# Pooling mixer of a two-layer decoder step: three chunks instead of four, a new order of its products, and sums of squares by TensorE

## The chip, the cores and the metric

One core of one Trainium2 chip runs the whole step as one program. The metric is the device time of one execution in microseconds (us). The engines are TensorE (PE in the profile; its weight loads are PEld), VectorE (DVE), ScalarE (ACT), GpSimd (POOL) and the sync engine (SP), which only issues transfers here.

## What is computed

Layer 0 is attention and a SwiGLU FFN, layer 1 a causal pooling mixer and a second SwiGLU FFN, over 1024 prompt positions and 64 sample positions (1088 columns) of width 1024. The change touches layer 1 between the two FFNs:

```python
xn = rms_norm(h, ln_mix[1])
# four channel groups of 256, windows w = 2, 4, 8, 16
#   mean_w(xn) over the last w positions, minus xn of the position itself
#   times pool_w[g] (256 x 256), all groups concatenated, times pool_scale
h = h + pool_mix(xn)
h = h + swiglu(rms_norm(h, ln_ffn[1]), w_gate[1], w_up[1], w_down[1])
```

The means over positions are products with small banded matrices; the sample rows take their earlier positions from state_pool.

## The kernel before, in words

The kernel is written by hand, engine by engine: each engine runs one fixed list of instructions, in order, and semaphores say what each waits for. Nothing is reordered or planned, so the order of the lists is the schedule.

The residual x lies with channels on partitions, 8 blocks (k) of 128 channels by 1088 columns. Every full-precision product is made of three products of operands split in a high and a low part: ScalarE copies the high part, VectorE subtracts it for the low part. The FFN is a Strassen-like scheme with seven products per unit (V11, V2, V1, V3, V21, V22, V4 are the seven operands made of the four quarters of a normed block, q = 0 to 6 their products). Units 0 and 1 use the first and the second half of the columns ("norm block" 0 and 1), unit 0 with 544 columns up to 544, unit 1 with the rest, and the same seven weight parts (`wc`), which ScalarE (`set_high`, L1546) and VectorE (`set_low`, L2006) prepare.

Between the FFNs:

- Transposes and norm by rows. `turn_rows(i)` (L2595, its products are L2602) transposes a row block i of 128 positions (block 8 is the 64 sample rows) into PSUM banks 0 and 1 or 2 and 3 in turn. ScalarE squares it (`row_square`, L1663) and takes the root, VectorE inverts (`row_invert`, L2159), ScalarE scales it into `yt` (`row_scale`, L1672), GpSimd multiplies the gain. The transposes of block i wait for the scale of block i - 2.
- Means. `band(c, k)` (L2624) makes the means of chunk c and channel block k in bank 4 + k % 4: per row block one 128-wide product (L2646) and one 16-wide (L2647); row block 0 has its own two (L2643, L2644), the sample block two with 64 columns (L2640, L2641). ScalarE copies the high part (`pooled_high`, L1723), VectorE makes the low part (`pooled_low`, L2238).
- Projection. `pool_group(c, kt)` (L2650, its products are L2325) runs six products into the same four banks, 4 + kt % 4. VectorE adds the result, scaled, to x (`pool_add`, L2036).
- Norm of the second FFN. ScalarE squares x (`chunk_square`, L1660), VectorE adds the eight squares of a chunk (`chunk_fold`, L1957), TensorE sums them over the partitions with a matrix of ones (`chunk_sum`, L2382), ScalarE takes the root (L1649), VectorE the reciprocal (`chunk_recip`, L1964). Then VectorE forms quarters (`norm_quarter`, L1976, four instructions), differences (`norm_sum`, L1985 to L1996), and low parts (`norm_low`, L2004).

Chunks are column ranges of x: 384, 256, 256 and 192 columns (row blocks 0 to 2, 3 and 4, 5 and 6, 7 and 8). TensorE runs means and projection of a chunk, then those of the next; the sum of a chunk's squares comes after the fourth block of means of the next. The two norm blocks of the FFN begin while the last chunks are still in work: VectorE interleaves the parts of norm block 0 with the additions of chunks 2 and 3; norm block 1 follows inside FFN unit 0. The first weights of the FFN load when 24 groups are done, x is stored (`x_kept`) when all additions are done.

Of the kernel before, what the change touches and what calls it, by code (L numbers as in the profile page):

```python
# [32 lines left out]
CH = {1: ((0, 272), (272, 272), (544, 272), (816, 272)), 3: ((0, 384), (384, 256), (640, 256), (896, 192))}  # L33
ROWS = ((0, 3), (3, 5), (5, 7), (7, 9))
NC = 4
CW = 384
# [73 lines left out]
def build_step(nc, d):  # L110

    st = ExitStack()
    with st:
# [280 lines left out]
        POOL_A = ADD0[3]  # L394

# [202 lines left out]
        def chunk_sum_bank(c):  # L598
            return 4 if c == NC - 1 else c

# [436 lines left out]
        def _(sp):  # L1037
# [123 lines left out]
            def set_load(layer, w):  # L1161

                if w == 0:
                    sp.wait_ge(group_done, ADD0[1 + 2 * layer] + 24)
# [23 lines left out]
            def ffn_sp(layer):  # L1188

                set_load(layer, 0)  # L1190
                sp.wait_ge(group_added, ADD_PER * (layer + 1))
# [28 lines left out]
        def _(pool):  # L1220
# [61 lines left out]
            def set_sum(layer, w, q):  # L1282
# [3 lines left out]
                if q in (3, 5):  # L1286
                    if w:
                        pool.wait_ge(part_done, done(layer, set_end(w - 1), q))
                    elif layer:
                        pool.wait_ge(band_done, ADD_PER)  # L1290
                    else:
                        pool.wait_ge(group_done, ADD_PER - 4 if q == 3 else ADD_PER - 2)
# [84 lines left out]
        def _(act):  # L1377
# [168 lines left out]
            def set_high(layer, w, q):  # L1546
# [3 lines left out]
                elif layer:  # L1550
                    act.wait_ge(band_done, ADD_PER)
# [110 lines left out]

            def row_square(i):  # L1663
# [62 lines left out]
            for k in range(KD):  # L1726
                pooled_high(0, k)
                if k % 2:
                    row_square(4 + k // 2)
                    row_scale(4 + k // 2)  # L1730
                if k == 3:
                    hi(POOL_U, 0, wpool)
            row_square(8)
            row_scale(8)
            for k in range(KD):
                chunk_square(3, 0, k)
            for k in range(KD):
                pooled_high(1, k)
            chunk_root(3, 0)
            for k in range(KD):  # L1740
                chunk_square(3, 1, k)
            for k in range(KD):
                pooled_high(2, k)
                if k == 4:
                    chunk_root(3, 1)
                if k == 5:
                    norm_high(1, 0, V11)
            for k in range(KD):
                chunk_square(3, 2, k)
                if k == 4:  # L1750
                    norm_high(1, 0, V1)
                if k == 6:
                    norm_high(1, 0, V22)
            for k in range(KD):
                pooled_high(3, k)
                if k == 4:
                    chunk_root(3, 2)
                if k == 6:
                    norm_high(1, 0, V21)
            set_high(1, 0, 0)  # L1760
            norm_high(1, 0, V2)
            for k in range(KD):
                chunk_square(3, 3, k)
                if k == 2:
                    set_high(1, 0, 1)
                    set_high(1, 0, 2)
                if k == 3:
                    norm_high(1, 0, V3)
                if k == 4:
                    norm_high(1, 0, V4)  # L1770
# [942 lines left out]
```

## Time and profile before

| | us |
|---|---|
| median of 3 runs | 2505.83 (2500.18 to 2505.84) |
| the profiled execution, its own time | 2498.2 |
| span of the profiled execution (first to last instruction) | 2496.2 |
| TensorE busy in the span | 2337.5 (94%) |
| VectorE busy | 1657.0 (66%) |
| ScalarE busy | 942.5 (38%) |

The page says that TensorE is the busiest engine and that its products of the FFN (L2584) make up half of the chain that ended last. Shares over the span mix stages with different limits, so the views to read are those of the stage: busy time by stretches with the granted clock (1.00 is 2.4 GHz, 0.50 is 1.2 GHz), the chain of waits, and the instructions in order of time. Matmuls overlap in the array, so the time that one product costs is read from the starts of successive ones, not from its own duration.

### The profile page before, as it was taken

How to read it: one execution, taken by the hardware profiler on the slowest of the kernel's cores; microseconds unless marked ns; L12 is line 12 of the kernel's file. 1: busy time of each engine (PE TensorE's matmuls, PEld its weight loads, DVE VectorE, ACT ScalarE, POOL GpSimd, SP SyncE). 2: the span in 40 equal slices, each digit the busy share in tenths (PEclk: the TensorE clock that was granted, in tenths of full speed). 3: DMA queues.
4: the chain of work that ended last, by engine and by line, in shares of the span. 5: the costliest groups of instructions: out<-in, count | busy, mean ns of one | idle time of the engine just before them, and what ended most of it. 6: DMA issues, size and time to landing. Idle time of an engine off the chain costs nothing.

```text
span 2496.2 us, 47458 instructions
## 1 busy us (share of the span) xinstructions
PE 2337.5 (94%) x18133; PEld 2151.1 (86%) x18133; DVE 1657.0 (66%) x3482; ACT 942.5 (38%) x2058; POOL 800.8 (32%) x815
## 2 busy tenths in 40 slices
PE   7999998888889979999999899988899999989997
PEld 6778876645568979999999899978899999989997
DVE  4312046555675497878787788748878777778867
ACT  5221133355674243434343222254434343432224
POOL 0020100045433014444443332650344343433335
PEclk9999999999998989999999999987899999999999
DMA  4322379964563023434345765312233434385742
GB/s 168 110 80 77 116 274 403 386 200 127 168 202 102 18 89 114 177 114 176 115 172 187 292 236 208 114 29 89 83 146 138 153 126 165 114 329 203 276 140 106
DMA packets 175088, 406.98 MB, mean 163 GB/s; under 512 B 9507, under 2 KB 111220, under 8 KB 165915
## 3 DMA queue, kind: packets, MB, share of 16 engines
q1 hardware_dynamic: 135283, 191.66, 22.4%
q10 hardware_dynamic: 33792, 164.90, 16.7%
q0 software_dynamic: 5808, 47.64, 5.5%
q8 instruction: 135, 2.21, 0.4%
q14 instruction: 70, 0.57, 0.1%
HBM read 299.37 MB, written 138.31 MB: 175 GB/s over the span
## 4 chain that ended last, share of the span: by engine, by line
PE 77%; DVE 7%; issue 5%; DMA 3%; ACT 3%; POOL 3%; SPq 2%; ACTq 0%; DVEq 0%; POOLq 0%
PE ps L2584 51%; PE ps L2325 13%; PE ps L2359 2%; PE ps L972 2%; PE ps L956 2%; PE ps L991 1%; DMA kraw<-cache_win_k_a 1%; PE ps L2414 1%; SPq L1082 1%; POOL wsum L1307 1%; POOL x L1328 1%; DMA wraw<-w_out 1%; DVE wc L2009 1%; ACT sm L860 1%; POOL wcf L1307 1%
## 5 line engine op out<-in xcount | busy, mean ns | idle before, releaser
L2584 PE MATMUL ps<-xnr,wc 128*128 128x272 f32 x6336 | 845.3, 292 | 38.4 <-issue 17.9
L2584 PEld LDWEIGHTS ps<-xnr,wc 128*128 128x128 f32 x6336 | 824.9, 192 | 41.6 <-issue 23.8
L2584 PE MATMUL ps<-x2b,wc 128*128 128x272 f32 x2376 | 317.2, 290 | 8.7 <-DVE x L2108 5.2
L2584 PE MATMUL ps<-x2a,wc 128*128 128x272 f32 x2376 | 316.8, 290 | 7.1 <-DVE ot L2054 2.8
L2584 PEld LDWEIGHTS ps<-x2b,wc 128*128 128x128 f32 x2376 | 306.2, 190 | 12.2 <-DVE x L2108 5.3
L2584 PEld LDWEIGHTS ps<-x2a,wc 128*128 128x128 f32 x2376 | 305.8, 189 | 10.2 <-issue 6.8
L2325 PE MATMUL ps<-wp,xn 128*128 128x512 f32 (+1 forms) x1080 | 245.4, 389 | 0.0
L2325 PEld LDWEIGHTS ps<-wp,xn 128*128 128x128 f32 (+1 forms) x1080 | 196.3, 182 | 48.9
L1307 POOL TENSOR_TENSOR wsum<-wr 128x512 f32<-128x512 f32 (+2 forms) x87 | 102.5, 1178 | 405.3 <-DMA wr<-w_up 170.1
L2009 DVE TENSOR_TENSOR wc<-wr,wc 128x512 fp32r<-128x512 f32 (+2 forms) x261 | 208.1, 797 | 5.3 <-ACT wc L1560 5.0
L1269 POOL TENSOR_TENSOR sm<-sm,pstat 128x128 f32<-128x128 f32 (+7 forms) x96 | 108.8, 1147 | 317.3 <-DVE pstat L733 317.3
L1307 POOL TENSOR_TENSOR wcf<-wr 128x512 f32<-128x512 f32 (+2 forms) x87 | 92.6, 1064 | 364.3 <-PE ps L2584 356.8
L1560 ACT ACTIVATE wc<-wr 128x512 fp32r<-128x512 f32 (+2 forms) x261 | 137.0, 526 | 178.8 <-PE ps L2584 167.6
L2108 DVE TENSOR_TENSOR x<-ps,x 128x272 f32<-128x272 f32 x400 | 172.8, 436 | 46.3 <-PE ps L2584 43.8
L1560 ACT ACTIVATE wc<-wcf 128x512 fp32r<-128x512 f32 (+2 forms) x176 | 95.1, 540 | 235.5 <-POOL wcf L1307 223.1
L2018 DVE TENSOR_TENSOR stg<-stgf,stg 128x272 fp32r<-128x272 f32 x280 | 153.0, 590 | 0.0
L2009 DVE TENSOR_TENSOR wc<-wsum,wc 128x512 fp32r<-128x512 f32 (+2 forms) x176 | 146.1, 830 | 9.4 <-ACT wc L1560 9.4
L1307 POOL TENSOR_TENSOR wcf<-wr,wsum 128x512 f32<-128x512 f32 (+2 forms) x87 | 96.0, 1103 | 108.0 <-PE ps L2584 104.8
L2009 DVE TENSOR_TENSOR wc<-wcf,wc 128x512 fp32r<-128x512 f32 (+2 forms) x176 | 126.1, 717 | 4.6 <-ACT wc L1560 4.4
L1560 ACT ACTIVATE wc<-wsum 128x512 fp32r<-128x512 f32 (+2 forms) x176 | 92.7, 536 | 73.8 <-PE ps L2584 63.4
L1586 ACT ACTIVATE ot<-ps 128x272 f32<-128x272 f32 x88 | 33.8, 384 | 223.6 <-PE ps L2584 212.9
L956 PE MATMUL ps<-qk 64*128 64x512 f32 (+3 forms) x384 | 84.1, 529 | 32.7 <-DVE pstat L719 31.7
(277 smaller groups left out, 3298.8 us busy)
## 6 DMA issues: line engine op xcount, KB each, us to landing
hidden<-stg ACTq DMA_DIRECT2D x40, 1904.0 KB, 6.6
xnr<-hidden ACTq DMA_DIRECT2D x40, 1088.0 KB, 9.6
wr<-w_up SPq DMA_DIRECT2D x22, 1024.0 KB, 5.4
wr<-w_gate SPq DMA_DIRECT2D x21, 1024.0 KB, 5.5
kraw<-cache_win_k_a SPq DMA_DIRECT2D x8, 2048.0 KB, 14.8
vraw<-cache_win_v_a SPq DMA_DIRECT2D x8, 2048.0 KB, 11.7
kraw<-cache_k_b SPq DMA_DIRECT2D x64, 256.0 KB, 5.7
vraw<-cache_v_b SPq DMA_DIRECT2D x64, 256.0 KB, 11.1
```

Source lines behind the costliest of these rows:

```text
L956: q_ = mm(ps[:, score_bank(i, s) + c0 // 512, 0:w], qk[rows, pair % 2, 0, i * P:(i + 1) * P], qk[rows, pair % 2, 1, c0:c0 + w], start=True ...
L972: q_ = pe.transpose(ps[:, 4 + t % 2, (k - k0) * P:(k - k0 + 1) * P], sm[:, u % 4, s, k * P:(k + 1) * P], ident[:])
L1269: pool.tensor_tensor(buf, buf, pstat[:, u % 4, s, 3:4].to_broadcast([P, n]), ALU.mult).then_inc(probs_ready, 1)
L1307: pool.tensor_tensor(dst, a, b, op).then_inc(set_sums, 1)
L1560: act.activation(set_cols(w, wc[:, q, 0]), set_source(layer, w, q), ACT.Copy).then_inc(set_hi, 1)
L1586: act.activation(ot[:, SAVED], ps[:, bank_at(u, 0), 0:BL], ACT.Copy).then_inc(parts_act, 1)
L2009: tt(set_cols(w, wc[:, q, 1]), set_source(layer, w, q), set_cols(w, wc[:, q, 0]).bitcast(F32), ALU.subtract).then_inc(set_lo, 1)
L2018: tt(hidden_place(b, tp, q, 1), hidden_plain(b, tp, q), hidden_place(b, tp, q, 0).bitcast(F32), ALU.subtract).then_inc(hidden_lo, 1)
L2108: tt(dst, src, dst, ALU.add).then_inc(parts_dve, 1)
L2325: r = mm(out, w(a), m(b_), start=(i == 0 and q_ == 0), stop=(i == n - 1 and q_ == 2))
L2359: r = mm(ps[0:n, proj_bank(i)], xn[:, k, a, i * P:i * P + n], wp[:, 0, b_, k], start=(k == 0 and q_ == 0), stop=(k == KD - 1 and q_ == 2))
L2584: r = mm(out, wc[:, q, a, kt * P:(kt + 1) * P], slot(moving_at(u, kt), q, b_), start=(q < 4 and kt == 0 and i == 0), stop=(kt == n - 1 and ...
```

## The change

- Three chunks: 384, 256 and 448 columns (row blocks 0 to 2, 3 and 4, 5 to 8).
- TensorE: the means of chunk 1 come ahead of the projection of chunk 0; the projection has banks 0, 1 and 2 of its own (`pool_bank`), the sums of squares banks 3 and 4. Each of the eight squares of a chunk is summed by TensorE with the matrix of ones, accumulating in PSUM (`square_sum`): those of chunk 0 between the groups of chunk 1, those of chunk 1 between the means of chunk 2, those of chunk 2 between and behind the groups of chunk 2. The VectorE additions of squares and the single sums of a chunk go.
- ScalarE: the scale of a row block comes one step later; the squares have two buffers, each freed by TensorE's sum.
- VectorE: all means' low parts of chunks 0 and 1 come ahead of the additions; the parts of norm block 0 that stood between the additions of chunk 3 now come behind the additions of chunk 2, and the reciprocal of the last chunk behind them instead of inside FFN unit 0.
- The load of the first FFN weights waits for 8 groups instead of 24; waits are counted anew.

```diff
-CH = {1: (...), 3: ((0, 384), (384, 256), (640, 256), (896, 192))}
-ROWS = ((0, 3), (3, 5), (5, 7), (7, 9))
+CH = {1: (...), 3: ((0, 384), (384, 256), (640, 448))}
+ROWS = ((0, 3), (3, 5), (5, 9))
+        def pool_bank(c, k):
+            return (KD * c + k) % 3
+        def pool_sum_bank(c):
+            return 4 if c == 2 else 3
...
 # ScalarE
+            def pool_root(c):
+                c0, cn = CH[3][c]
+                act.wait_ge(squares_summed, RT0[3] + c + 1)
+                act.activation(prstd[:, c0:c0 + cn], ps[:, pool_sum_bank(c), 0:cn], ACT.Sqrt, ...).then_inc(roots_ready, 1)
+            def pool_square(c, k):
+                c0, cn = CH[3][c]
+                act.wait_ge(group_added, POOL_A + KD * c + k + 1)
+                if k >= 2:
+                    act.wait_ge(squares_added, FD0[3] + 7 * c + k - 1)
+                elif c and k == 0:
+                    act.wait_ge(squares_added, FD0[3] + 7 * c)
+                elif c:
+                    act.wait_ge(squares_summed, RT0[3] + c)
+                act.activation(psq[:, k % 2, 0:cn], x[:, k, c0:c0 + cn], ACT.Square).then_inc(squares_ready, 1)
...
                 pooled_high(0, k)
                 if k % 2:
                     row_square(4 + k // 2)
-                    row_scale(4 + k // 2)
-                if k == 3:
+                    if k > 1:
+                        row_scale(3 + k // 2)
+                if k == 5:
                     hi(POOL_U, 0, wpool)
             row_square(8)
+            row_scale(7)
             row_scale(8)
             for k in range(KD):
-                chunk_square(3, 0, k)
+                pooled_high(1, k)
             for k in range(KD):
-                pooled_high(1, k)
-            chunk_root(3, 0)
-            for k in range(KD):
-                chunk_square(3, 1, k)
+                pool_square(0, k)
+            pool_root(0)
             for k in range(KD):
                 pooled_high(2, k)
...
+                pool_square(1, k)
+            pool_root(1)
+            norm_high(1, 0, V11)
+            for k in range(KD):
+                pool_square(2, k)
+                if k == 3:
+                    norm_high(1, 0, V1)
                 if k == 5:
+                    norm_high(1, 0, V22)
+                    set_high(1, 0, 0)
+            pool_root(2)
+            set_high(1, 0, 1)
+            norm_high(1, 0, V21)
...
 # VectorE
             row_invert(8)
             for k in range(KD):
                 pooled_low(1, k)
+            for c in range(2):
+                for k in range(KD):
+                    pool_add(c, k)
             for k in range(KD):
                 pooled_low(2, k)
+                if k == 2:
+                    chunk_recip(3, 0)
+                if k == 4:
                     norm_quarter(1, 0, 0, 0)
+            chunk_recip(3, 1)
             for k in range(KD):
                 pool_add(2, k)
+                if k == 1:
+                    norm_quarter(1, 0, 0, 1)
+                if k == 3:
                     norm_sum(1, 0, V1)
+                if k == 5:
                     norm_quarter(1, 0, 1, 1)
+            norm_sum(1, 0, V2)
             norm_low(1, 0, V11)
+            set_low(1, 0, 0)
+            norm_quarter(1, 0, 1, 0)
+            norm_sum(1, 0, V3)
+            norm_sum(1, 0, V4)
+            for q in range(1, PARTS):
                 norm_low(1, 0, NORM_LO[q])
                 set_low(1, 0, q)
+            chunk_recip(3, 2)
             ffn_dve(1)
...
 # TensorE
+            def square_sum(c, k):
+                pe.wait_ge(squares_ready, SQ0[3] + KD * c + k + 1)
+                if k == 0 and c == 1:
+                    pe.wait_ge(roots_ready, RT0[3] + 1)
+                if k == 0 and c == 2:
+                    pe.wait_ge(pooled_lo, POOL_N)
+                cn = CH[3][c][1]
+                mm(ps[:, pool_sum_bank(c), 0:cn], ones[:], psq[:, k % 2, 0:cn], start=k == 0,
+                   stop=k == KD - 1).then_inc(squares_summed if k == KD - 1 else squares_added, 1)
...
-            for c in range(NC):
-                if c:
-                    for k in range(KD):
-                        band(c, k)
-                        if k == 3:
-                            pe.wait_ge(rows_scaled, 9)
-                            chunk_sum(3, c - 1)
-                for kt in range(KD):
-                    pool_group(c, kt)
+            for k in range(KD):
+                band(1, k)
+            for kt in range(KD):
+                pool_group(0, kt)
+            for kt in range(KD):
+                pool_group(1, kt)
+                square_sum(0, kt)
+            for k in range(KD):
+                band(2, k)
+                square_sum(1, k)
+            for kt in range(KD):
+                pool_group(2, kt)
+                if kt >= 3:
+                    square_sum(2, kt - 3)
+            for k in range(5, KD):
+                square_sum(2, k)
             ffn(1)
```

## Rows read from the trace of the kernel before

**Rows 1.** Busy by stretches: length, PE, PEld, DVE, ACT, POOL, clock, DMA, GB/s.

```profile
1740.00:1760.00 20.00, 12.24 (x81) 11.64 (x80) 18.30 (x30) 6.09 (x8) 0.00 (x0) 0.84 0.42 165
...
1800.00:1900.00 100.00, 100.00 (x798) 100.00 (x797) 79.29 (x139) 40.10 (x95) 40.74 (x37) 1.00 0.45 171
```

**Rows 2.** Chain of waits: start, duration, what.

```profile
1734.38 0.42 DVE x L2036
...
1765.39 34.69 PE ps L2584 x251
```

**Rows 3.** TensorE in order of time: start, duration, line, shape, idle before.

```profile
1662.76 1.89 PE L2602 MATMUL ps<-ident,x 128*64 128x128 f32 x8 [3.09 <-ACT yt L1676]
1664.30 9.31 PE L2325 MATMUL ps<-xn,wpool 128*128 128x384 f32 x48
```

**Rows 4.** TensorE in order of time, chunks 1 and 2, full clock.

```profile
1677.38 0.89 PE L2382 MATMUL ps<-prstd,ones 128*128 128x384 f32 x2 [0.17 <-DVE prstd L1957]
1678.10 0.38 PE L2646 MATMUL ps<-bands,yt 128*128 128x128 f32 x2
...
1685.67 3.11 PE L2325 MATMUL ps<-xn,wpool 128*128 128x256 f32 x24 [0.97 <-DVE x L2036]
...
1691.67 0.47 PE L2646 MATMUL ps<-bands,yt 128*128 128x128 f32 x2
...
1692.11 0.68 PE L2382 MATMUL ps<-prstd,ones 128*128 128x256 f32 x2
1692.63 0.38 PE L2646 MATMUL ps<-bands,yt 128*128 128x128 f32 x2
```

**Rows 5.** TensorE in order of time, means of chunk 3.

```profile
1705.73 0.49 PE L2646 MATMUL ps<-bands,yt 128*128 128x128 f32 x2 [1.08 <-DVE x L2036]
...
1711.15 1.22 PE L2382 MATMUL ps<-prstd,ones 128*128 128x256 f32 x2
1712.16 0.63 PE L2646 MATMUL ps<-bands,yt 128*128 128x128 f32 x2
...
1712.88 0.67 PE L2640 MATMUL ps<-bands,stin 120*128 120x64 f32 x2
...
1714.09 0.79 PE L2646 MATMUL ps<-bands,yt 128*128 128x128 f32 x2
```

**Rows 6.** ScalarE in order of time, row block 4.

```profile
1649.58 1.02 ACT L1667 ACTIVATE yt<-ps 128x1024 f32<-128x1024 f32 x1
...
1651.24 1.11 ACT L1676 ACTIVATE yt<-ps,ytstat 128x1024 f32<-128x1024 f32 x1 [0.23 <-DVE ytstat L2163]
```

**Rows 7.** ScalarE in order of time, copies of means and a square.

```profile
1657.56 0.86 ACT L1723 ACTIVATE xn<-ps 128x384 fp32r<-128x384 f32 x2
...
1687.26 0.42 ACT L1660 ACTIVATE psq<-x 128x256 f32<-128x256 f32 x1 [0.49 <-DVE x L2036]
...
1692.30 0.38 ACT L1723 ACTIVATE xn<-ps 128x256 fp32r<-128x256 f32 x1 [0.51 <-PE ps L2647]
```

**Rows 8.** Busy by stretches of 2 us, columns as in rows 1.

```profile
1704.00:1706.00 2.00, 0.92 (x7) 0.71 (x7) 2.00 (x7) 1.04 (x2) 0.00 (x0) 1.00 0.40 92
...
1718.00:1720.00 2.00, 2.00 (x9) 1.76 (x9) 0.36 (x1) 1.33 (x2) 0.00 (x0) 0.50 0.00 0
...
1726.00:1728.00 2.00, 2.00 (x14) 2.00 (x14) 2.00 (x4) 1.61 (x4) 0.00 (x0) 0.69 0.00 0
```

**Rows 9.** VectorE in order of time, behind the last addition.

```profile
1735.50 0.69 DVE L2009 TENSOR_TENSOR wc<-wcf,wc 128x512 fp32r<-128x512 f32 x1
1736.10 1.28 DVE L2004 TENSOR_TENSOR x2a<-x2fa,x2a 128x1088 fp32r<-128x1088 f32 x1
1737.30 0.69 DVE L2009 TENSOR_TENSOR wc<-wr,wc 128x512 fp32r<-128x512 f32 x1
...
1741.51 1.74 DVE L1976 SCALAR_TENSOR_TENSOR xnrf<-x,gains,prstd 128x272 f32<-128x272 f32 x4
...
1743.52 1.34 DVE L1964 RECIPROCAL prstd<-prstd 128x192 f32<-128x192 f32 x1
```

More of the change, by code:

```diff
@@ L1289, in set_sum @@
                     elif layer:
-                        pool.wait_ge(band_done, ADD_PER)
+                        pool.wait_ge(band_done, POOL_N)
                     else:
@@ L1754, in _ @@
[L1754 to L1760, printed above, removed]
-            norm_high(1, 0, V2)
[L1762 to L1766, printed above, removed]
-                if k == 3:
-                    norm_high(1, 0, V3)
-                if k == 4:
-                    norm_high(1, 0, V4)
-                if k == 5:
-                    set_high(1, 0, 3)
-                    set_high(1, 0, 4)
@@ L1777, in _ @@
+            norm_high(1, 0, V2)
+            set_high(1, 0, 2)
+            norm_high(1, 0, V3)
+            set_high(1, 0, 3)
+            norm_high(1, 0, V4)
+            for q in range(4, PARTS):
+                set_high(1, 0, q)
             ffn_act(1)
@@ L2026, in _, with add @@
             head_recip(dve, 1)
-            def add(a, idx, k, c, scale=None):
+            def add(a, bank, k, c, scale=None):
                 c0, cn = CH[1 if scale is None else 3][c]
@@ L2033, in add @@
                 if scale is None:
-                    tt(dst, ps[:, 4 + idx % 4, 0:cn], dst, ALU.add).then_inc(group_added, 1)
+                    tt(dst, ps[:, bank, 0:cn], dst, ALU.add).then_inc(group_added, 1)
                 else:
-                    stt(dst, ps[:, 4 + idx % 4, 0:cn], scale, dst, ALU.mult, ALU.add).then_inc(group_added, 1)
+                    stt(dst, ps[:, bank, 0:cn], scale, dst, ALU.mult, ALU.add).then_inc(group_added, 1)
             def part_out(layer, u, name):
@@ L2178, in _ @@
                 c, k = divmod(idx, KD)
-                add(idx, idx, k, c)
+                add(idx, 4 + idx % 4, k, c)
                 if idx == 1:
@@ L2240, in pool_add @@
             def pool_add(c, k):
-                add(POOL_A + KD * c + k, KD * c + k, k, c, gains[:, 40 + k:41 + k])
+                add(POOL_A + KD * c + k, pool_bank(c, k), k, c, gains[:, 40 + k:41 + k])
             for k in range(KD):
@@ L2306, in _ @@
-            chunk_fold(3, 3, 7)
-            set_low(1, 0, 3)
-            for q in range(4, PARTS):
+            set_low(1, 0, 0)
[3 more added lines that the diff above has]
+            for q in range(1, PARTS):
                 norm_low(1, 0, NORM_LO[q])
                 set_low(1, 0, q)
+            chunk_recip(3, 2)
             ffn_dve(1)
@@ L2561, in unit @@
                         pe.wait_ge(set_lo, PARTS * set_number(layer, w) + q + 1)
+                    if layer and u == 0 and q < 3:
+                        pe.wait_ge(group_added, ADD_END[1] - 2 + q)
                     if u < 2:
@@ L2586, in unit @@
                     r.then_inc(part_done, 1)
-                    if u == 0 and q == 0:
-                        chunk_sum(1 + 2 * layer, NC - 1)
+                    if layer == 0 and u == 0 and q == 0:
+                        chunk_sum(1, NC - 1)
             def x_final(layer, i):
```

103 lines of the change are left out of this document (24 added, 79 removed).

## The prediction, made before the changed kernel was timed

> All times are microseconds from the start of the span unless they are called durations; "full" and "half" clock are the granted 2.4 and 1.2 GHz of TensorE.
>
> **What bounds the kernel now.** I read the busy time by stretches first. From 1800 on TensorE is busy 100.00 of 100 at full clock, and so the end moves only with the moment at which this dense run begins. Before it lies the stage of the change: between 1740 and 1760 TensorE works 12.24 of 20 while VectorE works 18.30 [rows 1]. The chain of waits gives the two marks that I use: the last addition of the pooling mixer (VectorE, 1734.38, done at 1734.8), and 1765.39, where 251 products of the second FFN follow without a break [rows 2]. That is the fourth of the seven products of FFN unit 1. So the question is how far the change moves the last addition, and how much VectorE work then lies between it and that product. Before, that tail is 1765.4 - 1734.8 = 30.6.
>
> **Prices.** At full clock one block of means (a 128-wide and a 16-wide product) takes 1691.67 to 1692.11 = 0.44, a sum over 256 columns with the matrix of ones 0.52 (to 1692.63), one over 384 columns 0.72 (1677.38 to 1678.10). By the slope 448 columns would take 0.82; the ends are 0.72 and 0.52 x 448/256 = 0.91. Four projection groups of 256 columns take 3.11, that is 0.78 each; eight of 384 take 9.31 with a little half clock in it [rows 3, 4]. No row has 448 columns: 0.78 x 448/256 = 1.36 and 9.31/8 x 448/384 = 1.36 agree. At half clock a sum of 256 takes 1.01 (1711.15 to 1712.16), a block of means 0.72 (1712.16 to 1712.88), 0.87 where it follows the sample block (I take 0.8), and the sample block 1.21 (to 1714.09) [rows 5]. At full clock I put that block at 0.7, a little over half of 1.21.
>
> **Part 1, the start.** Row block 4 is now scaled behind two further copies of means and the square of row block 5, and so on for each block. Before, block 4 is squared from 1649.58 and scaled from 1651.24, and its scale takes 1.11 [rows 6]; the transposes of block 8, waiting for ScalarE 3.09, begin at 1662.76 and the groups of chunk 0 at 1664.30 [rows 3]. After, two copies (0.86 for two, [rows 7]) and a square with its root (some 1.4 of the 1.66 between those two starts, the rest being a wait that the delay hides) stand in front: the scale of block 4 begins near 1654.5, and the transposes of block 6, which need its bank, at 1655.6. Between two sets of transposes there then lie one set (1.0 to 1.1), three blocks of means (1.3), a copy, a square and a scale (0.4 + 1.4 + 1.0) and some 0.2 of signals, 5.4 together: block 7 at 1661.0, block 8 at 1666.4, its end at 1667.9. At half clock transposes and means take 1.9 more a round, and the end is 1672. I take 1670.0, for the idle TensorE gaps here (1.8 twice, 3.1 once) are like the 3.09 before, behind which the clock was at half. The later splitting of the pool weights into their two parts hides in this.
>
> **Part 2, means of chunk 1 ahead of the projection.** 16 blocks: 7.0 at full clock, and 0.4 of wait, since the fifth needs the copy behind the scale of block 8. At half clock 16 x 0.8 = 12.8, in which that wait is hidden. After such gaps they begin at half clock, and nothing but blocks of means runs there, which did not lift it before (busy 2.00 of 2.00 at 0.50 in [rows 8]): 1682.8. Then the eight groups of chunk 0, which lift the clock: 9.3, and 1.5 for its late rise: 1693.6. TensorE loses its wait for additions, for three banks of their own serve groups of 1.16 each, and an addition takes 0.42 at 192 columns [rows 2] and surely under 0.9 at 384.
>
> **Part 3, squares summed by TensorE, chunk 0.** Eight times a group and a sum, 8 x (0.78 + 0.72) = 12.0, dense: 1705.6. What is removed is 28 VectorE additions of squares and four single sums; VectorE waits for TensorE from here, so its saving is worth nothing until the tail.
>
> **Part 4, the third stretch.** Here the step that decides: TensorE runs means(2, k), then sum(1, k); ScalarE runs copy(2, k), then square(1, k). Sum k needs square k, which stands behind copy k, which needs means k. So TensorE waits in each of the eight steps for a copy and a square: 0.19 from the end of the means to the copy (1692.11 to 1692.30), a copy of 448 columns (two of 384 take 0.86, so about 0.45 until the next begins; ends 0.38 and 0.38 x 448/256 = 0.67), a square of 0.42 [rows 7], and a signal back of about 0.1 (ends 0 and 0.2). That is 1.18, ends 1.0 and 1.5. A step at full clock is 3 x 0.44 + 0.7 + 1.18 + 0.52 = 3.72, eight are 29.8. At half clock it is 3 x 0.8 + 1.21 + 1.18 + 1.01 = 5.80, eight are 46.4.
> Which clock? Before, TensorE waited 1.08 inside the means with the sample block [rows 5]; it was busy 0.92 of the 2.00 up to 1706, still at full clock, and then fell to half; it stayed there, busy 2.00 of 2.00 with means, past 1718, and came back only between 1726 and 1728 in the projection [rows 8]. The new stretch has the same work and a gap of 1.18 in every step, so I take the fall, after about 5 us at full clock (1.3 steps), and no rise before the groups of chunk 2: 5.0 + 6.7 x 5.80 = 43.9, to 1749.5.
> The Trainium skill ("TensorE: Matmul & The Clock Gate", "Why this matters for your kernels") warns of single idle gaps well longer than these between bursts; by that rule the clock holds and the stretch costs 29.8. The trace differs where one gap of 1.08 was the longest before a fall, so I follow the row.
>
> **Part 5, chunk 2.** Three groups start at once, four come with a sum of 0.82 each, then the eighth and its addition: 3 x 1.36 + 4 x 2.18 + 1.36 + 0.8 = 15.0. The reciprocal of chunk 1 hides behind the first three. Coming from half clock I add 2.5: the last addition is done at 1767.0, which is 32.2 later than 1734.8.
>
> **Part 6, the tail on VectorE.** Before, 6.7 of it lie between the last addition and the first piece of the second norm block (1741.51). After, VectorE does there: three differences, the first low part and a weight part, a quarter (1.65), then six pairs. A pair takes 1735.50 to 1737.30 = 1.80, of which 1.20 are the norm part [rows 9]. So 4 x 1.20 + 0.60 + 1.65 + 6 x 1.80 = 17.85, or 11.1 more: before, it was interleaved with the additions of chunk 3. Then the reciprocal of the last chunk, 448 columns instead of 192 (1.34): 1.34 x 448/192 = 3.1, or 1.8 more. The rest is as before. Tail +12.9. The sums of squares still left at the last addition hide under it (four at 0.82, against 17.85), as do ScalarE's high parts of the same pieces, each of which it begins ahead of VectorE's low part, and the store of x.
>
> **Sum.** 32.2 + 12.9 = +45.1. Against the profiled execution, 2498.2 (span 2496.2 and 2.0 around it), this is 2543.3; that execution is 7.6 under the median 2505.83 and 2.0 under the fastest of the runs shown, so a median like the one before would read up to 2551. I keep 2543.
>
> **Rivals.**
> - Only the third stretch falls: 1667.9 + 7.4 + 9.3 + 12.0 + 43.9 + 17.5 = 1758.0, +23.2 + 12.9 = +36.1, 2534. For it: transposes lift the clock between the gaps. Against: pure means do not.
> - Only the start is at half clock: 1693.6 + 12.0 + 29.8 + 15.0 = 1750.4, +28.5, 2527.
> - The clock holds throughout: 1667.9 + 7.4 + 9.3 + 12.0 + 29.8 + 15.0 = 1741.4, +6.6 + 12.9 = +19.5, 2518. For it: means without gaps ran at full clock before 1696. The page's rule named above gives this one.
> - Not slower: ScalarE keeps ahead, so that neither the late scales nor the copy and square stop TensorE. Then 1664.3 + 7.0 + 9.3 + 12.0 + 8 x 2.54 + 15.0 = 1727.9, which is 6.9 earlier, and with the tail +6.0: 2504, within what can be told from no change (0.3%, 7.5). It decides only if all but 1.5 of the 13.5 us of ScalarE waits vanish; the order of the instructions speaks against it. Faster would need the tail of part 6 to hide as well.
>
> **How the numbers follow.** Both fall 0.55, only the third stretch 0.18, only the start 0.09, clock holds 0.12, ScalarE ahead 0.05, later than the range 0.01. Low end: start only, 2526.7, with waits of 1.0 instead of 1.18 (1.4) and a start 4 earlier: 2521. High end: 2543.3 + 2.4 (waits of 1.5) + 2.6 (all eight steps at half clock) + 2.2 (start at 1672) + 7.6 (the median's offset) = 2558. Outside lie 0.18. Slower 0.95, within 0.3% 0.04, faster 0.01.
>
> **What would show it.** In the profile after: the transposes of block 8 past 1666; a wait of TensorE for ScalarE of 1.0 to 1.5 before each of the eight sums of chunk 1; a granted clock of 0.5 over most of that stretch; the last pooling addition near 1767; 17.9 from it to the reciprocal of 448 columns; the dense run from about 1810. Wrong would be the stretch at clock 1.0 (minus 14), sums that do not wait, or norm parts done before the last addition.

## The result, and the profile after

The changed kernel takes 2538.35 us (median of 4 executions, 2533.53 to 2539.36), the kernel before beside it 2503.40 (4 executions, 2500.18 to 2505.84). The ratio is 1.0137 with a 95% interval of 1.0117 to 1.0157, so the change makes the kernel 35.0 slower. The prediction was 2543.3 with a range of 2521 to 2558. The profiled execution of after took 2533.53 (span 2531.1, that of before 2496.2, so 34.9 more).

The first product of the means comes at slightly different moments in each execution, because of scatter in stages ahead of the change. I therefore measure the stage from that product to the fourth product of FFN unit 1, the mark of [rows 2]. Before, these are the first line below and 1765.39: 122.85.

```profile
1642.54 0.58 PE L2643 MATMUL ps<-bands,yt 128*128 128x16 f32 x2 [5.04 <-POOL yt L1335]
```

After, TensorE in order of time (start, duration, line, shape, count, idle time before it and what ended it):

```profile
1644.15 0.58 PE L2625 MATMUL ps<-bands,yt 128*128 128x16 f32 x2 [5.04 <-POOL yt L1343]
...
1646.69 1.95 PE L2586 MATMUL ps<-ident,x 128*128 128x128 f32 x8
...
1670.90 1.89 PE L2586 MATMUL ps<-ident,x 128*64 128x128 f32 x8 [3.00 <-ACT yt L1703]
1672.58 0.64 PE L2628 MATMUL ps<-bands,yt 128*128 128x128 f32 x2
...
1680.63 9.28 PE L2309 MATMUL ps<-xn,wpool 128*128 128x384 f32 x54
...
1699.87 0.38 PE L2628 MATMUL ps<-bands,yt 128*128 128x128 f32 x2
...
1702.84 0.70 PE L2654 MATMUL ps<-psq,ones 128*128 128x256 f32 x2 [0.94 <-ACT psq L1688]
...
1740.64 1.22 PE L2654 MATMUL ps<-psq,ones 128*128 128x256 f32 x2 [0.94 <-ACT psq L1688]
1741.30 7.25 PE L2309 MATMUL ps<-xn,wpool 128*128 128x448 f32 x24
...
1800.88 3.06 PE L2568 MATMUL ps<-xnr,wc 128*128 128x272 f32 x12 [1.73 <-DVE xnr L2018]
```

The stage is 1800.88 - 1644.15 = 156.73, or 33.9 more. The rows give its pieces: transposes and first means up to the means of chunk 1 (1672.58), those means (8.05), the projection of chunks 0 and 1 (from 1680.63, 19.2), the third stretch with means of chunk 2 and sums of chunk 1 (1699.87 to 1741.30, 41.4), and chunk 2. The row of 54 products holds the eight groups of chunk 0 and the first of chunk 1. The line to look at is the sum: it waits 0.94 for ScalarE in every one of the eight steps. The table of waits of this stage says the same, and also that the additions of the pooling mixer no longer hold TensorE (columns: who waited for whom, total, times, longest):

```profile
PE ps L2654 <- ACT psq L1688: 7.5, 8, 0.9
...
PE ps L2586 <- ACT yt L1703: 6.3, 3, 3.0
```

By stretches (columns as in rows 1), the granted clock falls from 1.00 to 0.50 within the second step and stays there until the projection of chunk 2. These are the lines that answer to [rows 8]; ahead of them stand one of the start, behind the first late scale, and two of the means of chunk 1:

```profile
1658.00:1660.00 2.00, 2.00 (x12) 2.00 (x11) 0.02 (x1) 0.00 (x0) 1.48 (x1) 0.50 0.00 0
...
1672.00:1674.00 2.00, 2.00 (x12) 1.93 (x10) 0.00 (x0) 1.14 (x3) 1.18 (x1) 0.50 0.00 0
1674.00:1676.00 2.00, 2.00 (x20) 2.00 (x19) 0.15 (x1) 2.00 (x3) 0.66 (x1) 0.98 0.03 8
...
1702.00:1704.00 2.00, 1.16 (x8) 1.11 (x9) 0.62 (x1) 0.79 (x2) 0.00 (x0) 1.00 0.03 8
1704.00:1706.00 2.00, 1.78 (x12) 1.47 (x11) 0.00 (x0) 0.18 (x1) 0.00 (x0) 0.70 0.00 0
1706.00:1708.00 2.00, 1.28 (x4) 1.11 (x5) 0.62 (x1) 0.66 (x2) 0.00 (x0) 0.50 0.00 0
...
1744.00:1746.00 2.00, 2.00 (x8) 1.76 (x7) 0.82 (x2) 0.58 (x1) 0.00 (x0) 0.56 0.00 0
1746.00:1748.00 2.00, 2.00 (x12) 1.86 (x11) 1.83 (x4) 0.58 (x1) 0.00 (x0) 1.00 0.00 0
```

And VectorE behind the last addition, which answers to [rows 9]:

```profile
1756.43 0.68 DVE L2050 SCALAR_TENSOR_TENSOR x<-ps,gains,x 128x448 f32<-128x448 f32 x1 [0.99 <-PE ps L2309]
1757.03 1.28 DVE L2006 TENSOR_TENSOR xnrf<-x2fa,xnrf 128x1088 f32<-128x1088 f32 x1
...
1775.03 2.94 DVE L1978 RECIPROCAL prstd<-prstd 128x448 f32<-128x448 f32 x1
```

From the end of the last addition (1757.11) VectorE works 17.9 without a pause before the reciprocal begins, and 43.77 pass until the fourth product of unit 1; before it was 30.6. The 33.9 thus split into 20.7 up to the last addition and 13.2 behind it.

### The profile page after: what moved, and what is told of

The parts are those of the page before. It is cut to its first block, busy times and chain, and to the rows that moved or that the text cites. A ratio compares the mean times of both kernels' runs of the same rounds, so it can differ in the third digit from the quotient of the medians.

```text
span 2531.1 us, 47348 instructions
## 1 busy us (share of the span) xinstructions
PE 2359.5 (93%) x18125; PEld 2164.3 (86%) x18125; DVE 1643.4 (65%) x3437; ACT 938.3 (37%) x2041; POOL 798.3 (32%) x815
## 4 chain that ended last, share of the span: by engine, by line
PE 77%; DVE 6%; issue 5%; DMA 3%; ACT 3%; POOL 3%; SPq 2%; ACTq 0%; DVEq 0%; POOLq 0%
PE ps L2568 51%; PE ps L2309 14%; PE ps L2343 2%; DMA kraw<-cache_win_k_a 2%; PE ps L980 2%; PE ps L964 2%; PE ps L999 1%; SPq L1090 1%; PE ps L2398 1%; POOL wsum L1315 1%; DVE wc L2023 1%; PE ps L2628 1%; POOL x L1336 1%; PE ps L2654 1%; ACT sm L868 1%
## 5 line engine op out<-in xcount | busy, mean ns | idle before, releaser
L2568 PE MATMUL ps<-x2a,wc 128*128 128x272 f32 x2376 | 320.3, 292 | 14.4 <-DVE ot L2068 10.8
L2122 DVE TENSOR_TENSOR x<-ps,x 128x272 f32<-128x272 f32 x400 | 172.5, 435 | 45.9 <-PE ps L2568 43.5
## 6 DMA issues: line engine op xcount, KB each, us to landing
kraw<-cache_win_k_a SPq DMA_DIRECT2D x8, 2048.0 KB, 14.5
```

Source lines behind the costliest of these rows:

```text
L2122: tt(dst, src, dst, ALU.add).then_inc(parts_dve, 1)
L2568: r = mm(out, wc[:, q, a, kt * P:(kt + 1) * P], slot(moving_at(u, kt), q, b_), start=(q < 4 and kt == 0 and i == 0), stop=(kt == n - 1 and ...
```

## The experiments

Each kernel is the changed one with the edit shown, unless its paragraph says otherwise. Medians are compared with executions of the kernel before on the same chip; "stage" is always first means to fourth product of unit 1, read from the kernel's own trace (before 122.85, after 156.73). Where kernels timed on different chips are set against each other, the ratios and the stages say more than the medians.

**The squares ahead of the copies.** ScalarE begins two squares ahead, so that a square never stands behind the copy of the same step.

```diff
+            pool_square(1, 0)
+            pool_square(1, 1)
             for k in range(KD):
                 pooled_high(2, k)
-                pool_square(1, k)
+                if k < KD - 2:
+                    pool_square(1, k + 2)
```

> The changed kernel, with one thing undone: ScalarE makes the first two squares of chunk 1 ahead of the third stretch and from then on square k + 2 behind copy k, so that a sum never waits for the copy of its own step. My theory (waits first, and the clock falls because of them): the waits of 0.94 before the eight sums go, the stretch that took 41.4 us keeps full clock and takes 8 x (2.02 + 0.52) = 20.3 to 22, and the time falls by some 20 us, to about 2518. Rival (the clock falls because of the means with the sample block, with or without waits): the stretch stays at half clock and costs 8 x (3.6 + 1.0) = 37, so only 4 to 5 us go, to about 2534. Third possibility, that VectorE sets the end of the stage whatever TensorE does: under 2 us.

2512.89 (10 executions), ratio to before 1.0047 (1.0030 to 1.0065), so some 23 of the 35 come back (25 by the medians, 23.3 in the stage) because ScalarE's squares run two steps ahead. Two of the sums of chunk 1 in its order of TensorE, and then the stretch (columns as in rows 1):

```profile
1700.72 0.70 PE L2657 MATMUL ps<-psq,ones 128*128 128x256 f32 x2
...
1703.22 0.70 PE L2657 MATMUL ps<-psq,ones 128*128 128x256 f32 x2
```

```profile
1700.00:1720.00 20.00, 20.00 (x142) 18.42 (x141) 9.44 (x14) 8.06 (x17) 1.64 (x2) 1.00 0.00 1
```

No sum waits, the steps are 2.50 apart instead of 5.65, and the clock is 1.00. The stage is 133.45. Its last addition (done at 1732.46, the first means at 1642.77) comes 2.6 earlier in the stage than before, and yet the kernel is 10 slower: what is left is the tail, 43.8 against 30.6.

**Filler in the wait.** ScalarE's order stays as in the change; TensorE runs six unread products between the means and the waiting sum.

```diff
             for k in range(KD):
                 band(2, k)
+                if k == 0:
+                    pe.wait_ge(group_added, POOL_A + 2 * KD)
+                product(ps[:, 1, 0:256], [(lambda a: wpool[:, a, 0:P], lambda a: wpool[:, a, 256:512])] * 2)
                 square_sum(1, k)
```

> The changed kernel, with work added: in each of the eight steps of the third stretch TensorE runs six further products of 256 columns, whose result nobody reads, between the means and the waiting sum. The order on ScalarE, and so the wait for the copy and the square, is untouched. If the clock falls because TensorE pauses, the added 0.74 a step keep it up: a step takes about 3.5 (as the first one does) instead of 5.65, the stretch 28 instead of 41.4, and the time falls by some 13 us, to about 2525, by adding work. If the fall comes from the kind of means, it falls all the same, the products take 1.3 at half clock, the stretch 43 to 44, the time 2540.

2520.37 (7 executions), ratio 1.0072 (1.0049 to 1.0095): work was added, and the time fell by 18 (15.2 in the stage, 141.53). Its order of TensorE shows a filler and the sum behind it, and the next sum; below is the stretch:

```profile
1702.48 0.97 PE L2309 MATMUL ps<-wpool 128*128 128x256 f32 x6
1703.49 0.70 PE L2654 MATMUL ps<-psq,ones 128*128 128x256 f32 x2
...
1707.00 0.70 PE L2654 MATMUL ps<-psq,ones 128*128 128x256 f32 x2
```

```profile
1700.00:1728.00 28.00, 27.77 (x193) 24.44 (x191) 9.25 (x14) 7.38 (x17) 0.82 (x1) 1.00 0.00 1
```

Means, sample products, copies and squares are the same as after, a step is as long as after's first one (3.51), and the clock stays at 1.00. The run before it kept the clock without any added product. So it is TensorE's pauses, and not the kind of its products there, that cost the clock: the lockstep alone makes 28 of that stretch, the clock the other 13, and some 2 more behind it, since chunk 2 begins at full clock (1728.39 to 1742.29, 13.9, instead of 15.8).

**The scales as before.** Each row block's scale stands right behind its square again.

```diff
-                    if k > 1:
-                        row_scale(3 + k // 2)
+                    row_scale(4 + k // 2)
...
-            row_scale(7)
```

> The changed kernel, with the scale of a row block put back right behind its square. My theory (part 1 of the prediction): the transposes of block 8 begin 6.5 us earlier, at the 20.2 us behind the first means that the kernel before shows instead of 26.8, and all that follows moves with them: about 2532. Rival: the means of chunk 1 wait for the copies behind the last scale anyway, so that no more than 2 us come through: 2536 to 2538.

2526.67 (4 executions, 2524.65 to 2540.24), ratio 1.0115 (1.0063 to 1.0168). The stage is 149.93, so 6.8 shorter: as much as expected (6.5), but for another reason than the one I gave. Its order of TensorE, at the transposes of blocks 4 and 8 and in the third stretch, and then the stretch of the means of chunk 1:

```profile
1648.31 1.95 PE L2584 MATMUL ps<-ident,x 128*128 128x128 f32 x8
...
1662.83 1.04 PE L2584 MATMUL ps<-ident,x 128*64 128x128 f32 x8
1667.32 0.80 PE L2626 MATMUL ps<-bands,yt 128*128 128x128 f32 x2 [3.44 <-DVE wpool L809]
...
1714.60 0.70 PE L2652 MATMUL ps<-psq,ones 128*128 128x256 f32 x2 [0.94 <-ACT psq L1688]
...
1718.14 1.22 PE L2652 MATMUL ps<-psq,ones 128*128 128x256 f32 x2 [0.94 <-ACT psq L1688]
```

```profile
1667.00:1681.00 14.00, 13.68 (x65) 13.69 (x65) 4.24 (x12) 5.96 (x12) 9.19 (x11) 0.50 0.15 24
```

The transposes of block 8 do come 14.5 behind those of block 4 instead of 24.2. But TensorE then waits 3.44 for the split of the pool weights, which the late scales had covered, and runs the means of chunk 1 at half clock (13.7 instead of 8.05): the projection starts only 1.3 earlier in the stage, and itself takes 0.9 longer. What is gained comes from the third stretch, which is 6.8 shorter, for the same waits of 0.94 this time cost the clock only after the fourth step instead of within the second. When it falls differs from trace to trace; that it falls does not.

**A longer tail.** Four more VectorE subtractions over 1088 columns ahead of the last reciprocal.

```diff
+            dve.wait_ge(group_added, ADD_END[1])
+            for n in range(4):
+                tt(ot[:, STAGE:STAGE + 4], x[:, 0:4, 0:BL], x[:, 4:8, 0:BL], ALU.subtract).then_inc(extra, 1)
+                dve.wait_ge(extra, n + 1)
             chunk_recip(3, 2)
```

> The changed kernel, with four further VectorE subtractions of 1088 columns (1.2 us each) between the last weight part and the reciprocal of 448 columns, into space that is free then. My theory (part 6): VectorE alone sets the time from the last addition to the fourth product of FFN unit 1, so this distance, 43.8 before this edit, grows by 4.8 to 5.2, and the time with it, to about 2543. Rival: TensorE's own work or ScalarE's high parts set it: under 1.5 us more.

The added work in VectorE's order of time, then the fourth product of unit 1 in TensorE's:

```profile
1777.40 5.26 DVE L2297 TENSOR_TENSOR ot<-x 128x1088 f32<-128x1088 f32 x4
```

```profile
1808.57 2.43 PE L2573 MATMUL ps<-xnr,wc 128*128 128x272 f32 x12 [2.06 <-DVE xnr L2019]
```

The last addition was done at 1759.47 and the fourth product began at 1808.57: 49.1 instead of 43.77, 5.3 for 5.26 of work. Nothing covers VectorE there. The median, 2539.80 (4 executions, ratio 1.0155, 1.0110 to 1.0199), moved by 1.5 only; its interval is 22 wide and can't settle 5, so this verdict rests on the trace.

**Chunks 0 and 1 folded by VectorE.** Their squares are added by VectorE as before, with one sum over the partitions per chunk, and ScalarE makes these squares ahead of the third stretch; chunk 2 stays with TensorE. TensorE's order:

```diff
             for kt in range(KD):
                 pool_group(1, kt)
-                square_sum(0, kt)
+                if kt == 4:
+                    single_sum(0)
             for k in range(KD):
                 band(2, k)
-                square_sum(1, k)
+                if k == 1:
+                    single_sum(1)
```

> The squares of chunks 0 and 1 are folded by VectorE again and summed over the partitions by one product per chunk; those of chunk 2 stay on TensorE, and everything else is as in the kernel after. My theory is that the squares are the one thing of the change that ties TensorE to ScalarE in the third stretch, so that the eight waits of 0.94 and the fall of the clock go with them, and that the sixteen products (8 x 0.72 and 8 x 0.52 = 10.0, less two single ones of 1.2) go as well: a third stretch of about 8 x 2.0 = 16 to 17 us instead of 41.4, and some 5 less at chunk 0 unless VectorE's additions and folds (0.60 + 0.76 per group of 1.16) hold it there. That is 28 to 34 us under the kernel after: about 2507 (2503 to 2511), 2 to 9 under the kernel with the squares ahead (2512.9), and no longer slower than before by more than 0.4%. Rival, the sums cost TensorE nothing that VectorE's folds would not cost as well: 2513, as with the squares ahead. Rival, the fall comes from the copies and not from the squares: the third stretch still at half clock, above 2520.

2504.88 (12 executions), ratio 1.0015 (1.0002 to 1.0029), stage 126.40. That is 8.0 under the kernel with the squares ahead (7.1 in the stage): sixteen sums on TensorE in place of two are a loss even where they wait for nothing, because TensorE is the bound of that stretch and VectorE, with 12.62 of 19.00 busy, is not. Its tail is unchanged at 43.8. The stretch of its means of chunk 2:

```profile
1697.00:1716.00 19.00, 19.00 (x146) 17.78 (x145) 12.62 (x21) 7.12 (x14) 3.40 (x3) 1.00 0.00 1
```

**And the norm parts ahead of the additions.** The previous kernel, with norm block 0's quarters, differences, low and weight parts spread over the third stretch and between the additions of chunk 2, on VectorE and ScalarE. From VectorE's order:

```diff
+            chunk_recip(3, 0)
+            norm_quarter(1, 0, 0, 0)
...
+            norm_quarter(1, 0, 0, 1)
+            norm_sum(1, 0, V1)
+            for k in range(3, 6):
+                pooled_low(2, k)
+            norm_quarter(1, 0, 1, 1)
...
+            pool_add(2, 3)
+            norm_low(1, 0, V11)
+            set_low(1, 0, 0)
+            pool_add(2, 4)
+            norm_low(1, 0, V2)
...
-            for q in range(1, PARTS):
+            for q in range(4, PARTS):
```

> As the run before it (folds of chunks 0 and 1 on VectorE), and the parts of the second norm's block 0 are put into VectorE's and ScalarE's orders ahead of and between the additions of the last chunk, as the kernel before had them. My theory is that the 17.9 us between the last addition and the last reciprocal are VectorE's order and nothing else. With these parts ahead the stretch shrinks to about 8, the last pooling addition comes at most 3 later, and the time falls by 7 to 10: about 2498 (2493 to 2503). The tail from the last addition to the fourth product of FFN unit 1 should be 33 to 36 instead of 43.8. Rival, VectorE is the bound of the third stretch and of chunk 2, so that parts moved ahead push the additions back by as much: no change, 2504 to 2509, with a last addition 8 or more later.

2499.43 (12 executions), ratio 0.9993 (0.9980 to 1.0007), stage 119.41. Its last addition and reciprocal on VectorE and the fourth product of unit 1, in order of time, and then the stretch:

```profile
1732.59 0.67 DVE L2058 SCALAR_TENSOR_TENSOR x<-ps,gains,x 128x448 f32<-128x448 f32 x1
...
1739.19 2.94 DVE L1986 RECIPROCAL prstd<-prstd 128x448 f32<-128x448 f32 x1
...
1765.04 3.09 PE L2590 MATMUL ps<-xnr,wc 128*128 128x272 f32 x12 [2.75 <-DVE xnr L2026]
```

```profile
1700.00:1733.00 33.00, 30.53 (x172) 24.38 (x171) 32.71 (x47) 17.89 (x28) 3.60 (x2) 1.00 0.00 1
```

The reciprocal comes 5.9 behind the last addition instead of 17.9, and the tail is 31.8: 12.0 shorter. The last addition is 5.0 later in the stage, for VectorE is now full (32.71 of 33.00 from 1700 to 1733). Of the tail's 12.0, 7.0 are left. So it was the order that had made the tail, up to the 1.2 by which it is still longer than before.

**And the start.** The previous kernel, with each scale right behind its square, the split of the pool weights ahead of the first copies, copies of chunk 1 in ScalarE's gaps, and the wait for the low weights of unit 1 behind the means of chunk 1.

```diff
+            hi(POOL_U, 0, wpool)
             for k in range(KD):
                 pooled_high(0, k)
                 if k % 2:
                     row_square(4 + k // 2)
-                    if k > 1:
-                        row_scale(3 + k // 2)
+                    if k == 7:
+                        pooled_high(1, 0)
+                    row_scale(4 + k // 2)
...
```

> As the run before it, and at the start the scale of a row block stands right behind its square, the splitting of the pool weights and the copies of chunk 1 stand in the gaps of ScalarE's row work, and the wait for the low halves of unit 1's weights is put behind the means of chunk 1. My theory is that the three waits of TensorE for the late scales (1.66, 1.66 and 3.00 in the kernel after) and the wait for the pool weights that ate the gain of the scales alone (3.44) both go: the groups of chunk 0 start 7 to 9 us earlier, and the time falls by 5 to 9 from the run before it, to about 2490 (2486 to 2495), faster than the kernel before by 0.3 to 0.7%. Rival, as with the scales alone: the earlier means of chunk 1 run at half clock and give back what the start gained, so that the groups of chunk 0 come at most 2 earlier: 2496 to 2498.

> The kernel of the run e7_start_ahead once more, beside the next one on the same chip. Its profiled execution showed the transposes and means of the start at a granted clock of 0.50 without a pause from 1640.3 to 1671, 24.3 from the transposes of row block 4 to those of block 8, and so no gain at the start, while its executions fell into a group near 2486 and one near 2497, 11 apart. My theory is that these are starts at full and at half clock: where the profiled one is of the first group, the same stretch takes 14 to 16 at 1.00. Rival, the two groups come from something ahead of the change: the stretch is the same 24 in both and the first means begin about 10 earlier. Median again 2486 to 2493.

2489.14 (12 executions, 2483.54 to 2498.23), ratio 0.9961 (0.9945 to 0.9976), and once more 2493.43 (12 executions, 2482.37 to 2501.54), ratio 0.9960 (0.9942 to 0.9978). The two profiled executions differ. First the transposes of blocks 4 and 8 in the order of TensorE and the stretch in the one, then both in the other:

```profile
1642.83 1.95 PE L2610 MATMUL ps<-ident,x 128*128 128x128 f32 x8
...
1667.15 1.89 PE L2610 MATMUL ps<-ident,x 128*64 128x128 f32 x8
```

```profile
1640.00:1670.00 30.00, 29.72 (x142) 29.50 (x143) 9.08 (x13) 12.65 (x24) 9.53 (x5) 0.50 0.00 1
```

```profile
1655.39 1.95 PE L2610 MATMUL ps<-ident,x 128*128 128x128 f32 x8
...
1669.79 1.04 PE L2610 MATMUL ps<-ident,x 128*64 128x128 f32 x8
```

```profile
1655.00:1670.00 15.00, 15.00 (x122) 15.00 (x122) 5.71 (x10) 10.25 (x20) 5.01 (x4) 0.87 0.00 1
```

Behind the first means no wait for a scale is left in either. In the first, though, the start stays at half clock for 30 us without a pause, and the stage is 119.50, no shorter than without the edit (119.41). That is the outcome of the rival, but not for its reason: what runs at half clock is the start, and the means of chunk 1 behind it are mostly at full clock (8.0 to the projection at 1676.84, as in the change). In the second the clock rises, the 24.3 become 14.4 and the stage 107.21. Yet both spans are 2490, for the second came to its first means 12.6 later. The gain over the kernel without the edit is real (by the ratios some 8 in both comparisons, by the medians 10.3 and 6.0), but in the two traces it hangs on the clock of the start. The edit has four parts, and no run takes them singly. The scatter of this kernel has two sources, the clock of the start and the stages ahead of it, and I can't assign its two groups to one of them.

**And a filled start.** Four unread products in TensorE's wait for the first scaled row block (5.05).

```diff
             pe.wait_ge(bands_loaded, 16)
+            pe.wait_ge(parts_dve, by_dve(0, UNIT_L - 1, "x21"))
+            for n in range(4):
+                mm(ps[:, 6, 0:512], bands[:, 0:P], bands[:, 0:512], start=True, stop=True)
             for k in range(KD):
                 band(0, k)
```

> As the run before it, with four products of 512 columns, the bands times themselves, into a bank that nothing reads then, in the 5.05 in which TensorE waits for the first scaled row block. By my theory the half clock of the start comes from that wait and costs 8 to 10 in the executions that have it; with the fillers (some 4 of the 5.05 at full clock) the clock holds at 1.00 into the means, the stretch from block 4 to block 8 takes 14 to 16, and nearly all executions fall into the fast group: a median of 2483 to 2487, none above 2493. Rival, the clock at the start does not hang on that wait: two groups as in the run before it, or slower by up to 4 where the fillers run at half clock and delay the first means.

2480.96 (6 executions, 2476.20 to 2483.60), ratio 0.9915 (0.9895 to 0.9934): 21 under the kernel before and 57 under the change as it was made. The filler, the first means and the transposes of blocks 4 and 8 in the order of TensorE, then the stretch:

```profile
1638.27 3.60 PE L2692 MATMUL ps<-bands 128*128 128x512 f32 x8
1643.49 0.36 PE L2649 MATMUL ps<-bands,yt 128*128 128x16 f32 x2 [1.62 <-POOL yt L1343]
...
1644.82 1.07 PE L2610 MATMUL ps<-ident,x 128*128 128x128 f32 x8
...
1657.51 1.04 PE L2610 MATMUL ps<-ident,x 128*64 128x128 f32 x8
```

```profile
1645.00:1658.00 13.00, 13.00 (x121) 13.00 (x120) 6.51 (x11) 10.53 (x20) 5.96 (x4) 1.00 0.01 1
```

The clock holds at 1.00 from the first means, blocks 4 to 8 take 12.7, the stage is 104.87, and all 6 executions lie within 7.4 of each other (the kernel without the filler, twice 12: 14.7 and 19.2). Against the two traces without the filler the stage is 14.6 and 2.3 shorter: the filler gives back most where the start had stayed at half clock.

**The same filler in the kernel before.** The edit just shown, in the kernel before the change.

> The kernel before, with the same four products of 512 columns in its wait for the first scaled row block (5.04). It separates what the filler alone brings from what the change brings once its orders are mended. Before, the start was at half clock only from the first means (1642.54) to about 1648.8, and its other fall is that around 1704 to 1726, which the filler doesn't reach. My theory: the first stretch gets 2 to 4 shorter, the rest stays, and the time is 2497 to 2500, some 16 above the kernel of the run e8_start_filled (2480.96). Rival, the filler is worth the same here as there (12 or more under the run without it): 2490 or less, and then the three chunks bring less than half of the difference.

2499.36 (12 executions), ratio 0.9984 (0.9971 to 0.9997), stage 1763.15 - 1643.69 = 119.46, or 3.4 shorter. First the stretch of the start in the kernel before, then the first means, the fourth product of unit 1 and the stretch with the filler:

```profile
1640.00:1650.00 10.00, 7.46 (x41) 7.49 (x42) 0.85 (x2) 2.28 (x4) 4.66 (x2) 0.56 0.01 2
```

```profile
1643.69 0.37 PE L2643 MATMUL ps<-bands,yt 128*128 128x16 f32 x2 [0.50 <-POOL yt L1335]
...
1763.15 2.70 PE L2584 MATMUL ps<-xnr,wc 128*128 128x272 f32 x12 [2.21 <-DVE xnr L2004]
```

```profile
1640.00:1650.00 10.00, 9.50 (x65) 7.44 (x64) 1.45 (x4) 4.97 (x9) 4.67 (x3) 0.96 0.01 2
```

In the old order only some 6 us of the start had run at half clock, and the transposes of block 8 come 3.0 earlier in the stage without them (17.26 instead of 20.22 behind the first means). So of the 21 that the last kernel gains, the filler alone is worth 4 in the old order; some 17 (0.9915 / 0.9984 = 0.9931) come from the three chunks, the orders of the last runs and the filler together. No run has four chunks with these orders, so what the three chunks themselves bring is open.

## Why the prediction was right, and where it was not

Direction, the main mechanism (waits in the third stretch, a fall of the clock, a longer tail) and time were right, the time with help from errors. I added 45.1 to a profiled execution of 2498.2; what came was 35.0, on a median of 2503.4. The base was 5.2 low and the sum 10 high. By the steps, each from the first means on:

| step | predicted | measured |
|---|---|---|
| part 1, up to the means of chunk 1 | 27.5 | 28.4 |
| part 2, those means | 12.8 | 8.05 |
| parts 2 and 3, projection of chunks 0 and 1, sums of chunk 0 | 22.8 | 19.2 |
| part 4, third stretch | 43.9 | 41.4 |
| part 5, chunk 2 to the end of the last addition | 17.5 | 15.8 |
| part 6, last addition to the fourth product of unit 1 | 43.5 | 43.8 |

- **Part 1** held, and its mechanism shows in waits of 1.66, 1.66 and 3.00 for the late scales, but the run of the scales alone shows that undoing it by itself buys 1.3: the split of the pool weights, which I costed at nothing since it "hides in this", is what comes next (3.44).
- **Part 2 was the step that failed.** I let the means of chunk 1 run wholly at half clock because "nothing but blocks of means runs there, which did not lift it before". In the trace after, the granted clock is 0.50 in 1672 to 1674 and 0.98 in 1674 to 1676, while nothing but such means ran. They took 4.8 less than predicted, and the eight groups of chunk 0, which I had begin at half clock, took 8.1 instead of 10.8. In the run of the scales alone the same means did stay at 0.50 (13.7 us, 13.68 of 14.00 busy), so the traces show both outcomes, and one row was too little to take either as sure. What came was neither "both fall" nor the first rival, only the third stretch falls: the start did run at half clock behind each late scale (0.50 in 1658 to 1660), and then the means of chunk 1 rose. That the first rival's +36.1 lies near the 33.9 of the stage is luck: its chunk 1 means end 3.7 too early, its later steps are 6.2 too long and its tail is 0.3 too short.
- **Part 3.** A group of 256 columns with a sum of 384 takes 1.36 (1691.45 to 1692.81; 1.50 predicted, 0.78 and 0.72 read singly): products of two kinds in a row cost less than the sum of the prices read where each stood behind something else. Part 5 has the same error, 1.96 for a group and a sum of 448 columns (1748.79 to 1750.75) against 2.18.
- **Part 4** was right in kind: eight waits, a fall, no rise before the groups of chunk 2 (0.56 in 1744 to 1746, 1.00 behind that). The wait is 0.94 instead of 1.18. Copy and square took 0.44 and 0.41, as priced; shorter were the two handovers, 0.04 from the end of the means to the copy (1701.90 to 1701.94; I had read 0.19 from the start of the next product) and 0.05 from the square to the sum, for which no row had given a number. The fall came some 5 us into the stretch, as taken. The Trainium skill ("TensorE: Matmul & The Clock Gate", "Why this matters for your kernels"), which I set against the row, warns of far longer idle gaps between bursts. The trace differs: eight gaps of 0.94 lost the clock, and the two runs without those gaps kept it. So the rival of 2518, in which the clock holds, did not come, and the row decided rightly.
- **Part 6** was right to 0.3, and the longer tail and the norm parts ahead confirm it from both sides: +5.3 for 5.26 added, 12.0 less with the order mended. The fourth product came at 1800.88, where the prediction's "about 1810" was late by the errors ahead of the tail. Before the changed kernel had run, this was the one term that could be counted instruction by instruction in durations read at the very place.
- The rival on the other side, ScalarE ahead and no difference (2504), did not come; it takes the folds on VectorE, with the squares ahead of the third stretch, to reach 2504.88, and there the waits for the late scales remain.

What stays open is what decides when the clock rises again. The same transposes and means held 0.50 for 30 us in one execution of one kernel and rose some 6 us behind the first means in others, and the means of chunk 1 held it for 13.7 us in one kernel and ran at full clock after 2 us of them in another. In which step of the lockstep it falls (second in one trace, fifth in another) is not explained by any run here either.

## What to carry to other kernels

When an operation moves from one engine to another, ask first whether the order of the feeding engine lets it arrive early: one square behind one copy per step cost some 23 us, and letting the squares run two steps ahead gave that back. Count the work that an edit pushes behind the last event on which the next stage waits, instruction by instruction: that term is exact where the clock terms are not. And where TensorE must wait, a few unread products in the wait can be worth more than the wait itself, but only as much as half clock would have cost behind it: 4 us in the old order, where the clock rose by itself after some 6 us, and some 12 in the new one, where it stayed at half for 30 us in one of two traces.

## What the runs showed of the hardware

Adding six products per step made the kernel 18 us faster, since the granted clock stayed at 1.00 where it had fallen to 0.50 with pauses of 0.94 per step. The clock can stay at half under a stream of products: it stayed at 0.50 through 30 us of one start in which TensorE was busy for 29.72, while in another execution of the same kernel it rose some 6 us behind the first means. And the clock has its price in what follows a pause: from block 4 to block 8 the start's transposes and means take 12.7 at full clock (1.00), 14.4 where the clock rises on the way (0.87), and 24.3 at half clock.
